# Second mixer: squared input tiles added in pairs on GpSimd before TensorE sums them

## The diff under test

GpSimd adds each odd tile of squares to the even one before it, in place. TensorE waits for that addition instead of for the square, and makes one product per pair. The last of the four products is issued behind the small products of tiles 1 and 2, not directly behind the third sum.

```diff
+    in_folded = sem("input_squares_folded")
...
         if on["rwkv"]:
+            for c in range(4):
+                pool.wait_ge(sq_done, SQ["rwkv"] + c + 1)
+                pool.tensor_tensor(RW.sq[:, 2 * c, :], RW.sq[:, 2 * c, :], RW.sq[:, 2 * c + 1, :], ALU.add)\
+                    .then_inc(in_folded, 1)
...
             def input_sums(c):
-                pe.wait_ge(sq_done, SQ["rwkv"] + c + 1)
-                for k in (2 * c, 2 * c + 1):
-                    ins = nc.tensor.matmul(bank[6][:, 0:T], ones, RW.sq[:, k, :], start=k == 0, stop=k == KT - 1)
-                return ins
+                pe.wait_ge(in_folded, c + 1)
+                return nc.tensor.matmul(bank[6][:, 0:T], ones, RW.sq[:, 2 * c, :], start=c == 0, stop=c == 3)
...
             small_products(0)
             input_sums(2)
+            for k in (1, 2):
+                small_products(k)
             input_sums(3).then_inc(ss_done, 1)
-            for k in range(1, KT):
+            for k in range(3, KT):
                 ins = small_products(k)
             ins.then_inc(lora_ps, 1)
```

## The computation

```python
def _rmsnorm(x, g):
    xf = x.astype(jnp.float32)
    y = xf * lax.rsqrt(jnp.mean(xf * xf, axis=-1, keepdims=True) + RMS_EPS)
    return (y * g.astype(jnp.float32)).astype(x.dtype)
...
def _rwkv7_mixer(h, mu, w_rkv, ...):
    xx = jnp.pad(h, ((0, 0), (1, 0), (0, 0)))[:, :-1] - h
    xs = h[None] + xx[None] * mu[:, None, None, :]
    rkv = jnp.einsum('pbtd,pde->pbte', xs[:3], w_rkv)
    xv, xw, xa, xg = xs[2], xs[3], xs[4], xs[5]
    log_w = -jax.nn.softplus(-(w0 + jnp.tanh(xw @ w_la) @ w_lb)) - 0.5
    ...
    a = jax.nn.sigmoid(a0 + (xa @ a_la) @ a_lb)
    g = jax.nn.sigmoid(xg @ g_la) @ g_lb
```

## The kernel as it stood

| what | before |
| --- | --- |
| time, median of 3 | 1057.31 us (1056.78 to 1058.25) |
| span of the profiled execution | 1055.0 us |
| TensorE busy (PE) | 1038.3 us, 98% |
| VectorE busy (DVE) | 715.8 us, 68% |
| ScalarE busy (ACT) | 536.1 us, 51% |
| GpSimd busy (POOL) | 32.6 us, 3% |
| chain that ended last | PE 84%, DVE 10%, ACT 2%, issue 2% |

### Profiler output for the unedited kernel

One profiled execution on the slowest core, in us unless ns is written; L12 is line 12 of the kernel. 1 busy time (PEld: TensorE's weight loads), 2 busy tenths in 40 slices (PEclk: granted clock), 3 DMA queues, 4 the chain that ended last, 5 costly groups with the idle time before them and its releaser, 6 DMA issues.

```text
span 1055.0 us, 21161 instructions
## 1 busy us (share of the span) xinstructions
PE 1038.3 (98%) x8984; PEld 1008.7 (96%) x8984; DVE 715.8 (68%) x1007; ACT 536.1 (51%) x639; POOL 32.6 (3%) x39
## 2 busy tenths in 40 slices
PE   7999999999999999999999999999999999999997
PEld 7999999999997899999999999999898999999997
DVE  6989665455567787666565567899978666555454
ACT  7847553434446464355445346897543255443431
POOL 0004000000000000000000000042000000000000
PEclk9999999999999999999999999999999999999999
DMA  9722475546744646565555553424100257555511
GB/s 293 222 81 82 160 262 177 194 166 203 275 157 141 219 160 204 159 186 211 186 172 184 182 191 120 140 73 152 58 2 2 64 179 253 183 189 171 196 40 40
DMA packets 119057, 167.01 MB, mean 158 GB/s; under 512 B 5840, under 2 KB 99664, under 8 KB 118608
## 3 DMA queue, kind: packets, MB, share of 16 engines
q1 hardware_dynamic: 117808, 165.92, 47.9%
q10 hardware_dynamic: 1184, 0.17, 0.1%
HBM read 165.03 MB, written 1.05 MB: 157 GB/s over the span
## 4 chain that ended last, share of the span: by engine, by line
PE 84%; DVE 10%; ACT 2%; issue 2%; SPq 1%; DMA 1%; DVEq 0%; ACTq 0%
PE banks L2084 25%; PE banks L2086 25%; PE banks L2085 24%; DVE sb_w_low L1237 2%; DVE sb_arena L1917 1%; DVE sb_state L1914 1%; DMA sb_raw<-in_w_in 1%; PE banks L2668 1%; PE banks L2535 1%; SPq L539 1%; PE banks L2779 0%; DVE sb_arena L1405 0%; DVE sb_state L1402 0%; PE banks L2838 0%; PE banks L2822 0%
## 5 line engine op out<-in xcount | busy, mean ns | idle before, releaser
L1237 DVE TENSOR_TENSOR sb_w_low<-sb_raw,sb_w_high 128x2048 fp32r<-128x2048 f32 x148 | 338.0, 2289 | 242.1 <-ACT sb_w_high L660 242.0
L660 ACT ACTIVATE sb_w_high<-sb_raw 128x2048 fp32r<-128x2048 f32 x148 | 281.8, 1911 | 262.9 <-PE banks L2086 261.7
L2084 PE MATMUL banks<-sb_act_high,sb_w_low 128*128 128x256 f32 x1352 | 386.3, 286 | 1.1 <-DVE sb_arena L1790 0.7
L2086 PE MATMUL banks<-sb_act_high,sb_w_high 128*128 128x256 f32 x1352 | 381.9, 282 | 0.0
L2085 PE MATMUL banks<-sb_act_low,sb_w_high 128*128 128x256 f32 x1352 | 380.0, 281 | 0.0
L2084 PEld LDWEIGHTS banks<-sb_act_high,sb_w_low 128*128 128x128 f32 x1352 | 254.6, 188 | 3.3 <-DVE sb_arena L1790 0.9
L2085 PEld LDWEIGHTS banks<-sb_act_low,sb_w_high 128*128 128x128 f32 x1352 | 255.9, 189 | 0.5 <-issue 0.2
L2084 PE MATMUL banks<-sb_hidden_high,sb_w_low 128*128 128x256 f32 x896 | 253.6, 283 | 0.0
L2086 PEld LDWEIGHTS banks<-sb_act_high,sb_w_high 128*128 128x128 f32 x1352 | 253.4, 187 | 0.0
L2086 PE MATMUL banks<-sb_hidden_high,sb_w_high 128*128 128x256 f32 x896 | 253.4, 283 | 0.0
L2085 PE MATMUL banks<-sb_hidden_low,sb_w_high 128*128 128x256 f32 x896 | 251.9, 281 | 0.0
(11 more groups left out here) (443 smaller groups left out, 1048.6 us busy)
## 6 DMA issues: line engine op xcount, KB each, us to landing
sb_raw<-in_ffn_w SPq DMA_DIRECT2D x64, 1024.0 KB, 5.2
sb_raw<-in_w_up SPq DMA_DIRECT2D x16, 1024.0 KB, 5.4
sb_raw<-in_w_down SPq DMA_DIRECT2D x16, 1024.0 KB, 5.0
sb_raw<-in_sgu_w_in SPq DMA_DIRECT2D x16, 1024.0 KB, 5.3
sb_raw<-in_rwkv_w_rkv SPq DMA_DIRECT2D x12, 1024.0 KB, 5.2
sb_raw<-in_w_in SPq DMA_DIRECT2D x8, 1024.0 KB, 9.6
sb_raw<-in_sgu_w_out SPq DMA_DIRECT2D x8, 1024.0 KB, 4.9
sb_raw<-in_w_out SPq DMA_DIRECT2D x4, 1024.0 KB, 5.1
```

What stands on the lines that cost most here:

```text
L660: nc.scalar.activation(whi[s][:], raw[s][:], ACT.Copy).then_inc(hi_done, 1)
L1237: nc.vector.tensor_tensor(wlo[s][:], raw[s][:], f32(whi[s][:]), ALU.subtract).then_inc(lo_done, 1)
L2084: nc.tensor.matmul(dst, l_lo, r_hi, start=start, stop=False, **kw)
L2086: return nc.tensor.matmul(dst, l_hi, r_hi, start=False, stop=stop, **kw)
```

## Timing with the edit

New time over old: 1.002, so close to no change.

The changed kernel takes 1059.15 us, median of 14 runs (1058.77 to 1060.83), against 1057.3 us before (1056.69 to 1058.37, 14 runs). The ratio is 1.002 with a 95% interval of 1.0012 to 1.0028, so the change costs about 2 us (1.3 to 3.0 us): slower by an amount that is small and clear. The runs of each kernel fall into two groups some 1.4 us apart (before 1056.69 to 1057.34 and 1058.04 to 1058.37 us, after 1058.77 to 1059.37 and 1060.31 to 1060.83 us), so a ratio, which is estimated from all runs, need not be the quotient of the medians.

A forecast was written before the change was run, and what follows sets the result against it. TensorE was taken to bound the kernel where the change acts; its gain of about 2 us is lost in waits, and the scale's delay, about 1 us, passes into the end: 1058.3 us, 8 in 10 between 1056.6 and 1060.0.

The forecast's parts named there:

- The last sum behind the small products of two tiles: At the input sums: two small products precede the last sum, which ends near 653.2; the scale starts about 1.1 us later.
- TensorE's wait for the sigmoid has no slack: At the gate's sigmoid: what TensorE gains before it is given back; the scale's delay, about 1 us, passes into the end.
- What TensorE sheds is lost in waits for GpSimd: At the sums: about 2 us shed; the two products saved before the first small product are lost waiting for GpSimd.
- I take about 0.8, as nothing here resembles the slow ones: GpSimd's addition per pair, between square and sum: about 0.8 us, where additions of this size took 0.73 to 2.61 us.
- The strongest way to the other side: From scale to sigmoid: ScalarE and VectorE absorb the delay, TensorE keeps some 1.5 us: 1055.8 us; no own chance given.

## Looking back

### Why the prediction was right in its direction and too small in its size

The main cause is the later start of the scale on ScalarE, which waits for the last sum of squares. Counted from the MLP's last product, the scale starts 2.19 us later with the change (8.45 instead of 6.26 us), and the stretch from that product to TensorE's first product behind the gate's sigmoid grew by 2.20 us; the rest of the span kept its length to 0.01 us. Forecast were 1058.3 us, 1.0 us more than before; measured were 1059.15 us and a ratio of 1.002 (1.0012 to 1.0028), about 2 us more.

- **The last sum behind the small products of two tiles, some 2.9 us of TensorE's work, delays the scale.** Right. With this order alone, and the eight sums of before, the scale started 1.81 us later and the stretch grew by 1.83 us; the kernel took 1058.56 us, a ratio of 1.0013 (1.0004 to 1.0022).
- **TensorE's wait for the sigmoid has no slack, so the delay passes into the end.** Right. ScalarE and VectorE took 15.09 to 15.12 us from the start of the scale to the end of the sigmoid in the kernel before, the change and four variants of them. Before, TensorE's product started at 667.38, 0.10 us behind the sigmoid; after, TensorE idled 1.14 us for the first scaled input and 0.96 us for the sigmoid. With the small products of four tiles ahead of the last sum instead of two, the scale came another 2.87 us later and the stretch grew by another 3.95 us (in TensorE's wait of 4.00 us its granted clock fell to 0.50 there, and the last 1.1 us came with that).
- **What TensorE sheds is lost in waits for GpSimd.** Right, with a smaller sum: about 2 us were forecast to be shed, and TensorE was busy 1.4 us less. It waited 0.47 us for the second pair's addition, so the first small product started 1.52 us behind the MLP's last product instead of 1.65 us, and then 1.12 us for the third pair's.
- **"I take about 0.8, as nothing here resembles the slow ones", of a GpSimd addition.** This is the term that was mis-sized. The first, second and fourth took 0.72 to 0.82 us, the third 1.16 us. The larger part of the miss is a term that the forecast left out: what an addition does to VectorE. A pair of VectorE's operations that ran beside the additions took 1.36 us instead of 0.87 us, and an addition to the residual 0.91 us instead of 0.69 us, so the third pair's square came 0.7 us later. With the additions made beside the unchanged kernel, read by nobody, VectorE showed the same durations, and the scale came 0.71 us later. Together the third sum started 1.15 us later than before (4.43 instead of 3.28 us behind the MLP's last product), 0.7 us of it from the square and 0.36 us from the longer addition, where the forecast had it unmoved; that is the difference between the 1.1 us forecast for the scale and the 2.19 us measured.
- **The strongest way to the other side, that ScalarE and VectorE absorb the delay,** did not happen in any of the six kernels: behind the stretch, to the end of the span, all took 387.60 to 387.70 us.
- **What the forecast did not ask: what the additions cost with the last sum left directly behind the third.** That kernel took 1059.26 us, as long as the change, though its scale started only 0.92 us later than before. In its profiled execution TensorE's granted clock fell to 0.50 behind three waits for GpSimd, and that cost 1.5 us. So the order costs by itself, but the additions without it were no cheaper.

The slowing of VectorE fits what the Trainium skill says in "SBUF — State Buffer", section "Who interferes with whom": "A DVE instruction with two SBUF inputs contends with a GpSimd instruction that reads SBUF". The trace agrees: the slowed operations (1.36 instead of 0.87 us, 0.91 instead of 0.69 us) read two tiles of SBUF, and the one that takes its first input from PSUM overlapped an addition and kept 0.68 us.

What stays open: how much of the third addition's 1.16 us was waiting for VectorE. It started at 650.53, while VectorE's operation of 650.42 with two SBUF inputs ran for 0.69 us; that it waited for that one is argued, not shown.

### What to carry to other kernels

Work taken off the busiest engine need not shorten a kernel: here TensorE was busy 1.4 us less and the kernel took 2 us more, because others wait for the result of that work. Ask when the last piece of that result arrives, and count from there. GpSimd was not a free helper beside VectorE: price an addition there with its own time (0.72 to 1.16 us here), the wait of its reader (up to 1.12 us), and what it adds to VectorE's operations with two SBUF inputs (0.7 us ahead of the third square). And an order that puts other products in front of a waited-for sum keeps TensorE busy, but moves the sum: the first two tiles' small products cost the scale 1.81 us, as there had been slack ahead of it, and the next two their whole length, 2.87 us.

### What the runs showed of the hardware that was not expected

TensorE's granted clock can fall after waits of no more than about a microsecond each; this is seen in one profiled execution. With the additions on GpSimd and the last sum directly behind the third, TensorE waited 0.46, 1.12 and 0.99 us ahead of the second, the third and the last sum; the granted clock was 0.50, which is 1.2 GHz, from 654 to 656 us, and a product of the low-rank matrices started every 0.21 us instead of 0.12 us. In the change, where small products fill the place between the third and the last sum, and only the waits of 0.47 and 1.12 us ahead of the second and the third remained, it stayed at 1.00 through the sums. In the kernel with the small products of four tiles ahead it fell during a single wait of 4.00 us and was 0.50 for 6 us, from 664 to 670, five of them with TensorE at work again.
